# A decoder layer on one core: the first data of the attention stage and of the last stage loaded in the stage before, and the cache values' product moved into a ring of four PSUM banks

## The chip, the cores and the metric

One Trainium2 chip, one core. The metric is the device time of one execution in microseconds (us), as a median over runs. One further execution was recorded by the profiler; its times are counted from the first instruction.

## What is computed

One inference step of one decoder layer, for a prompt of 2048 tokens and for 8 sequences of 4 new tokens with 8192 past positions each (64 pages of 128 in a paged pool). Width 1024, all in float32.

```
h = x + W_out . concat[ DilatedMix(qa,ka,va), DiffAttn(qb,kb,vb) ]     q/k/v from one projection of RMSNorm(x)
y = h + W_down . relu(W_up . RMSNorm(h))**2                            then a final RMSNorm

def diff_attention_core(q, k, v, valid, lam):
    sc = einsum('nqhce,nkhce->nhcqk', q, k) * e**-0.5
    a = softmax(where(valid, sc, -inf))
    return einsum('nhqk,nkhe->nqhe', a[:, :, 0] - lam * a[:, :, 1], v)
```

DilatedMix is, per head, three softmax branches over strided windows, merged by their denominators. `lam` is the exponential of two dot products of 64-vectors, their difference, and a constant. The new keys, values and the shifted windows are outputs too.

## The kernel before, in words

The program is three blocks, one after the other, with all engines meeting between them: `project` (normalisation, projection, rotation, and keys and queries stored transposed in DRAM), `attend` (all attention) and `mlp` (output projection, MLP, last norm).

**Order of work.** Every engine has its own program in each block, written out by hand, and runs it in order; semaphores join them. SP (the sync engine) issues nearly all loads and stores, POOL those of the cache values. A load that stands behind a wait on SP's queue waits too.

**`project`** goes twice (`h` = 0, 1) over 17 tiles of tokens (`it` 0 to 16; 16 is the tile of the new tokens). In `step`, for `h` = 1, SP loads the transposed input of the next tile (L221), then stores keys and values (L235), then `qT` and `kT` (L247).

**`attend`** interleaves two programs. `prompt()` walks units `u` (a tile of 128 queries of a head pair), each in parts `j`: `scores` puts a product in `s_ps`; `biased` on VectorE (DVE) adds a mask and takes the minimum; `exps` on ScalarE (ACT) exponentiates; `turn_keys` on TensorE (PE) transposes the probabilities into PSUM banks called `turn`; ACT or DVE copies them out; `product` multiplies them with the values. `scored(u)` says that scores run three or two units ahead. `decode()` walks 8 sequences with `NC` = 9 chunks each (8 of the paged cache, 1 of the window), a chunk being two halves `h` of four pages: `turn_cache` transposes the cached keys, four 128x128 blocks to one `turn` bank, and ACT (even `e`) or DVE (odd `e`) copies them to `kT`; `cache_scores` multiplies with the queries into `c_s`; on DVE `maxima` takes the row maximum and sets the shift; ACT exponentiates (`cache_exps`); `turn_prob` transposes; `cache_values` multiplies with the cached values; on DVE `add` adds that to `acc`. `together()` deals out decode steps over prompt steps by `PACE`, computed from costs of the steps; the costs are not touched by the change. Three halves of keys and of values fit on the chip (`HK`, `HV` = 3), and SP loads half h+3 when half h has been transposed.

**PSUM in `attend`**: eight banks. Two `s_ps`, three `turn` (`TURNS` = 3), `o_ps`, `c_s` and `c_o_ps`, which holds only the cache values' product. The `turn` banks are a ring: every use has a number, given out by `use(...)` in the order in which PE comes to them, and use n waits until use n-3 has been copied (`after_copy(pe, n - TURNS)`). `cache_values` waited only for its own last `add` (`co_added`).

**Start of `attend`** on SP: the page table; the first 128 columns of the keys and the queries of block 0 (`load_k(0, 0, P)`, `load_q(0, 0, P)`, four DMAs); the mask `bias_near`; the rest of the same block (four DMAs more); values; the second mask; class values; the four `lambda` vectors; then the first cache keys (`load_keys(0)`, `load_keys(1)`), block 1, and `load_keys(2)`; then `together`. DVE clears `q_rows`, waits for the vectors, multiplies and sums them, waits for ACT's exponential, and only then comes to `biased(0)`. At unit 3 of each group of eight, SP stores a small tensor `near` to DRAM, waits for it to land, and loads it back in another order (`near_across`, L872 and L880), which `distances` on DVE waits for.

**Start of `mlp`**: SP loads half of the first block of 128 columns of `w_out` (L1845), the attention output `mixT` of the first tokens (L1846, L1847), the other half of the columns (L1848), the differential heads' part of `mixT` (into `d_y`, L1817), input rows, gains, then column block 1 (`load_cols(1)`, L1801). ACT rounds each block of weights to `up_hi` (L2138, L2142, L2050), DVE subtracts to `up_lo`; both halves go into three products for each chunk (`columns`). `begin()` on PE: column block 0 with the dilated half, the heads' sums of squares, transposes of the input, column block 1 with the dilated half, then the rest.

Of the kernel before, what the change touches and what calls it, by code (L numbers as in the profile page):

```python
# [18 lines left out]
F32 = mybir.dt.float32  # L19
I32 = mybir.dt.int32  # L20
ALU = mybir.AluOpType
# [3 lines left out]
P = 128  # L25
# [45 lines left out]
def project(nc, io, keep):  # L71
# [14 lines left out]
    with ExitStack() as ctx:  # L86
# [9 lines left out]
        x = [sb(f"a_x{b}", [P, D]) for b in range(2)]  # L96
        xs = sb("a_xs", [P, D])
# [77 lines left out]
        with nc.Block() as block:  # L175
            @block.sync
            def _(sp):
# [15 lines left out]

                def prologue():
# [271 lines left out]

CH = 8
# [5 lines left out]
def attend(nc, io, keep):  # L473
# [8 lines left out]
    TURNS, WB, OB, QB, KB, VB, CB = 3, 4, 2, 2, 6, 5, 5  # L482
# [107 lines left out]
    turn_keys_no, turn_inv_no, turn_coef_no, turn_cache_no, turn_prob_no = {}, {}, {}, {}, {}  # L590
# [25 lines left out]
    def count_decode():  # L616
# [6 lines left out]
        for n in range(ND):  # L623
            for c in range(NC):
                yield
# [3 lines left out]
                yield from turns(chunk_after(n, c), range(2, 4))  # L629
                yield  # L630
# [4 lines left out]
    with ExitStack() as ctx:  # L635
# [3 lines left out]
        q_pair = [sb(f"b_q_pair{i}", [P, 2, 512], F32R) for i in range(QB)]  # L639
        q_swap = [sb(f"b_q_swap{i}", [P, 2, 512], F32R) for i in range(QB)]  # L640
        k_pair = sb("b_k_pair", [P, 2, KB, 512], F32R)
        v = [sb(f"b_v{i}", [P, 4, P]) for i in range(VB)]
        bias_near = sb("b_bias_near", [P, 2 * P])
        bias_class = sb("b_bias_class", [P, 4 * P])
# [19 lines left out]
        lam_rows = sb("b_lam_rows", [P, 4 * HD])  # L664
        lam_prod = sb("b_lam_prod", [P, 2, HD])
# [4 lines left out]
        ck = [sb(f"c_k{i}", [P, H, GW]) for i in range(HK)]  # L670
# [35 lines left out]
        cs_ps, co_ps = ps("c_s"), ps("c_o_ps")  # L706
# [5 lines left out]
        near_bias_in, far_bias_in = sem("b_near_bias_in"), sem("b_far_bias_in")  # L712
        first_in = sem("b_first_in")
# [24 lines left out]
        co_full, co_added, l_added = sem("c_o_full"), sem("c_o_added"), sem("c_l_added")  # L738
# [48 lines left out]

        FILL_AT = {4: 2, 12: 3, 18: 4}
# [9 lines left out]
        with nc.Block() as block:  # L798
# [22 lines left out]
            def _(sp):  # L821
                def load_q(n, at=0, end=512, landed=None):
                    if n >= 2 * NP * 4:
                        return
                    pair, cols = n // 4, slice(n % 4 * 512 + at, n % 4 * 512 + end)
                    landed = landed or q_in[n % QB]
                    whole = io["qT"][pair, :, :, cols].rearrange("(m d) f n -> (d f) m n", m=2)
                    sp.dma_start(q_pair[n % QB][:, :, at:end].bitcast(F32), whole).then_inc(landed, 16)
                    for f in range(2):
                        half = io["qT"][pair, :, 1 - f, cols].rearrange("(m d) n -> d m n", m=2)  # L830
                        sp.dma_start(q_swap[n % QB][f::2, :, at:end].bitcast(F32), half).then_inc(landed, 16)
# [1645 lines left out]
```

## Time and profile before

| what | us |
|---|---|
| median of 3 runs (lowest, highest) | 3727.57 (3727.4, 3733.72) |
| the profiled execution: its own time | 3721.39 |
| its span, first to last instruction | 3719.7 |
| PE busy | 3561.8 |
| DVE busy | 2205.0 |
| ACT busy | 1548.4 |

How to read it: busy is the time in which an engine had an instruction; the idle rest of PE is 158 us. In the rows below, a timeline row is start, duration, engine, line, operation, tiles, and in brackets the idle time of the engine just before with what ended it. SPq rows are the issue of a DMA, not its transfer. Block borders are near 631 us and 1990 us.

### The profile page before, as it was taken

How to read it: one execution, taken by the hardware profiler on the slowest of the kernel's cores; microseconds unless marked ns; L12 is line 12 of the kernel's file. 1: busy time of each engine (PE TensorE's matmuls, PEld its weight loads, DVE VectorE, ACT ScalarE, POOL GpSimd, SP SyncE). 2: the span in 40 equal slices, each digit the busy share in tenths (PEclk: the TensorE clock that was granted, in tenths of full speed). 3: DMA queues.
4: the chain of work that ended last, by engine and by line, in shares of the span. 5: the costliest groups of instructions: out<-in, count | busy, mean ns of one | idle time of the engine just before them, and what ended most of it. 6: DMA issues, size and time to landing. Idle time of an engine off the chain costs nothing. (4 is left out here: it accounts for less than half of the span.)

```text
span 3719.7 us, 67206 instructions
## 1 busy us (share of the span) xinstructions
PE 3561.8 (96%) x23274; PEld 3110.8 (84%) x23274; DVE 2205.0 (59%) x4715; ACT 1548.4 (42%) x2980; POOL 354.7 (10%) x668
## 2 busy tenths in 40 slices
PE   8999998899999999999898999999999999999998
PEld 7887885677777676777677999999999999999998
DVE  5443111455555666666675667666676757676665
ACT  3222111455555545445454444444354434444432
POOL 0000000122222222222220000000000000000000
PEclk9999999899999999999999999999999999999999
DMA  6556444898988979787874655365465546554552
GB/s 216 170 170 208 144 144 141 277 318 273 314 278 285 321 239 315 239 298 254 273 255 132 199 168 173 120 222 164 125 198 188 159 129 194 169 169 131 186 161 92
DMA packets 549420, 763.35 MB, mean 205 GB/s; under 512 B 51928, under 2 KB 362968, under 8 KB 547833
## 3 DMA queue, kind: packets, MB, share of 16 engines
q1 hardware_dynamic: 499769, 543.01, 46.2%
q0 software_dynamic: 48768, 216.05, 17.0%
q8 instruction: 174, 2.85, 0.3%
q14 instruction: 133, 1.09, 0.1%
q10 hardware_dynamic: 576, 0.35, 0.0%
HBM read 674.46 MB, written 151.65 MB: 222 GB/s over the span
## 5 line engine op out<-in xcount | busy, mean ns | idle before, releaser
L2279 DVE TENSOR_TENSOR d_y<-d_y,d_dps 128x416 f32<-128x416 f32 x640 | 370.2, 585 | 232.2 <-PE d_dps L1904 232.2
L1902 PE MATMUL d_dps<-d_u_hi,d_down_hi 128*128 128x416 f32 x1280 | 457.6, 357 | 11.7 <-DVE d_y L2279 11.7
L1904 PE MATMUL d_ups<-d_h_hi,d_up_lo 128*128 128x416 f32 x1280 | 451.8, 353 | 0.0
L1904 PE MATMUL d_dps<-d_u_hi,d_down_lo 128*128 128x416 f32 x1280 | 451.6, 353 | 0.0
L1902 PE MATMUL d_ups<-d_h_hi,d_up_hi 128*128 128x416 f32 x1280 | 449.9, 352 | 0.0
L1903 PE MATMUL d_dps<-d_u_lo,d_down_hi 128*128 128x416 f32 x1280 | 446.9, 349 | 0.0
L1903 PE MATMUL d_ups<-d_h_lo,d_up_hi 128*128 128x416 f32 x1280 | 446.7, 349 | 0.0
L806 POOL DMA_DIRECT2D c_v<-in_v_cache x512 | 275.7, 538 | 917.3 <-issue 917.3
L1157 PE MATMUL turn<-ident,c_k 128*128 128x128 f32 x2304 | 317.6, 280 | 27.2 <-DMA c_k<-in_k_cache 9.4
L446 PE MATMUL a_zps<-a_w_hi,a_xT_hi 128*128 128x512 f32 (+1 forms) x816 | 325.7, 399 | 2.1 <-DVE a_xT_lo L340 2.1
L448 PE MATMUL a_zps<-a_w_hi,a_xT_lo 128*128 128x512 f32 (+1 forms) x816 | 325.3, 399 | 0.0
L447 PE MATMUL a_zps<-a_w_lo,a_xT_hi 128*128 128x512 f32 (+1 forms) x816 | 322.5, 395 | 0.0
L1157 PEld LDWEIGHTS turn<-ident,c_k 128*128 128x128 f32 x2304 | 257.0, 143 | 64.0 <-issue 24.6
L2221 DVE TENSOR_TENSOR d_up_lo<-d_up_raw,d_up_hi 128x1024 fp32r<-128x1024 f32 x199 | 243.0, 1221 | 106.2 <-ACT d_up_hi L2050 106.1
L1539 DVE COPY c_kT<-turn 128x512 f32<-128x512 f32 x288 | 197.6, 690 | 159.2 <-PE turn L1157 158.0
L1050 PE MATMUL b_s<-b_k_pair,b_q_pair 128*128 128x256 f32 (+3 forms) x616 | 240.0, 398 | 32.1 <-DVE b_part L1432 12.3
L2056 ACT CAST d_down_hi<-d_down_raw 128x2048 fp32r<-128x2048 f32 x80 | 152.6, 1908 | 266.6 <-PE d_dps L1904 246.3
L296 ACT COPY a_z<-a_zps 128x512 f32<-128x512 f32 (+1 forms) x102 | 59.7, 586 | 477.9 <-PE a_zps L448 477.9
L1902 PEld LDWEIGHTS d_dps<-d_u_hi,d_down_hi 128*128 128x128 f32 x1280 | 240.3, 188 | 19.2 <-DVE d_y L2279 15.1
L2050 ACT CAST d_up_hi<-d_up_raw 128x1024 fp32r<-128x1024 f32 x199 | 207.3, 1042 | 101.8 <-PE d_ups L1904 88.4
L1903 PEld LDWEIGHTS d_dps<-d_u_lo,d_down_hi 128*128 128x128 f32 x1280 | 240.6, 188 | 6.3 <-issue 2.6
L1903 PEld LDWEIGHTS d_ups<-d_h_lo,d_up_hi 128*128 128x128 f32 x1280 | 240.4, 188 | 4.8 <-issue 0.8
(221 smaller groups left out, 6631.9 us busy)
## 6 DMA issues: line engine op xcount, KB each, us to landing
c_k<-in_k_cache SPq DMA_DIRECT2D x512, 256.0 KB, 4.2
c_v<-in_v_cache POOLq DMA_DIRECT2D x512, 256.0 KB, 4.8
d_up_raw<-in_w_up SPq DMA_DIRECT2D x160, 512.0 KB, 4.3
d_down_raw<-in_w_down SPq DMA_DIRECT2D x80, 1024.0 KB, 5.4
out_ka_win<-in_ka_state POOLq DMA_DIRECT2D x32, 832.0 KB, 5.6
out_va_win<-in_va_state POOLq DMA_DIRECT2D x32, 832.0 KB, 5.2
d_up_raw<-in_w_out SPq DMA_DIRECT2D x39, 512.0 KB, 4.2
b_k_pair<-kT SPq DMA_DIRECT2D x31, 512.0 KB, 7.7
```

The source lines that it names most:

```text
L446: nc.tensor.matmul(dst, x_hi, w_hi[i][:, c, :], start=(c == 0), stop=False)
L447: nc.tensor.matmul(dst, x_hi, w_lo[i][:, c, :], start=False, stop=False)
L448: m = nc.tensor.matmul(dst, x_lo, w_hi[i][:, c, :], start=False, stop=(c == KC - 1))
L806: eng.dma_start(dst[:, g, :], io[src[0]][bass.ds(page, 1)].rearrange("o p d -> (o p) d")).then_inc(landed, 16)
L1050: ins = nc.tensor.matmul(s_ps[mp][:, at:at + cols], rows, keys, start=(i == 0), stop=(i == 1))
L1157: ins = nc.tensor.transpose(turn[n % TURNS][:, g * P:(g + 1) * P], ck[h % HK][:, g, p * P:(p + 1) * P], keep["ident"][:])
L1902: nc.tensor.matmul(dst, w_hi, x_hi, start=first, stop=False)
L1903: nc.tensor.matmul(dst, w_hi, x_lo, start=False, stop=False)
L1904: return nc.tensor.matmul(dst, w_lo, x_hi, start=False, stop=last)
L2050: nc.scalar.copy(up_hi[n % UB][:], up_raw[n % 2][:]).then_inc(up_hi_ready, 1)
L2221: nc.vector.tensor_tensor(up_lo[n % UB][:], up_raw[n % 2][:], up_hi[n % UB][:].bitcast(F32), ALU.subtract).then_inc(up_lo_ready, 1)
L2279: nc.vector.tensor_tensor(part, part, d_ps[k % DB][:, 0:W], ALU.add).then_inc(d_used, 1)
```

## The change

1. `project`, SP, at `h` = 1, `it` = 15: ahead of the input loads of the last tile it waits for the stores of the tiles before, then loads the first 128 key columns, the whole query block 0 (512 columns, straight and swapped) and `bias_near` into tensors that outlive the blocks. 2. `attend` starts with `load_k(0)` alone; the first scores read `first_k`. 3. The lambda work of DVE and ACT moves to units 1 and 2. 4. The block `w_out` columns 0 and the dilated half of `mixT` for the first tokens are loaded near the end of `attend`, and ACT and DVE round and subtract the columns there. 5. `TURNS` is 4, `c_o_ps` is gone, the cache values' product takes a number of the ring, and DVE runs `add` before `maxima`. 6. Several tensors share their place on chip.

```diff
@@ project, SP
+                def first_loads():
+                    pairs = lambda name, cols: io[name][0, :, :, cols].rearrange("(m d) f n -> (d f) m n", m=2)
+                    sp.dma_start(keep["first_k"][:].bitcast(F32), pairs("kT", slice(0, P))).then_inc(keep["first_in"], 16)
+                    sp.dma_start(keep["q_pair"][:].bitcast(F32), pairs("qT", slice(0, 512))).then_inc(keep["first_in"], 16)
+                    for f in range(2):
+                        half = io["qT"][0, :, 1 - f, 0:512].rearrange("(m d) n -> d m n", m=2)
+                        sp.dma_start(keep["q_swap"][f::2].bitcast(F32), half).then_inc(keep["first_in"], 16)
+                    sp.wait_ge(x_turned, 2 * NTT)
+                    sp.dma_start(keep["lead"][:, 0:2 * P], io["bias_near"]).then_inc(keep["first_in"], 16)
...
+                    if isinstance(it, int) and h and it == NT - 1:
+                        sp.wait_ge(stored[0], 1 + 96 * (NT - 1) + 16 * 2 * ND)
+                        sp.wait_ge(stored[1], 1 + 96 * NT)
+                        first_loads()
@@ attend
-    TURNS, WB, OB, QB, KB, VB, CB = 3, 4, 2, 2, 6, 5, 5
+    TURNS, WB, OB, QB, KB, VB, CB = 4, 4, 2, 2, 6, 5, 5
...
             for c in range(NC):
+                if c:
+                    use(turn_value_no, (n, c - 1), 1)
                 yield
                 yield from turns(chunk_after(n, c), range(0, 2))
                 use(turn_prob_no, (n, c), 0)
                 yield
                 yield from turns(chunk_after(n, c), range(2, 4))
+                if c == NC - 1:
+                    use(turn_value_no, (n, c), 1)
...
-        cs_ps, co_ps = ps("c_s"), ps("c_o_ps")
+        cs_ps = ps("c_s")
...
+                def load_first_mix():
+                    for i in range(OB):
+                        sp.wait_ge(o_out[i], 16 * NDIL // OB)
+                    sp.dma_start(keep["loads"][:, 0:NP * MLP_W].rearrange("p (c n) -> p c n", c=NP),
+                                 io["mixT"][0:NP, :, 0:MLP_W].rearrange("c p n -> p c n")).then_inc(keep["first_mix_in"], 16)
+
+                def load_first_cols():
+                    sp.wait_ge(o_copied, NDIL)
+                    sp.dma_start(keep["lead"][:, :].rearrange("p (c n) -> p c n", c=KC), io["w_out"].rearrange(
+                        "(c p) n -> p c n", p=P)[:, :, 0:P]).then_inc(keep["cols_ready"], 16)
...
+                            if j == 0 and u == NU - 12:
+                                load_first_cols()
...
                                 if h + HK < 2 * NCH:
                                     sp.wait_ge(turned, turn_cache_no[(*which, e)] + 1)
                                     load_keys(h + HK)
+                                elif h % HK == 0:
+                                    sp.wait_ge(turned, turn_cache_no[(*which, e)] + 1)
+                                    load_first_mix()
...
                 sp.dma_start(table[:], io["page_table"]).then_inc(table_in, 16)
-                load_k(0, 0, P, first_in)
-                load_q(0, 0, P, first_in)
-                sp.dma_start(bias_near[:], io["bias_near"]).then_inc(near_bias_in, 16)
-                load_k(0, P)
-                load_q(0, P)
+                load_k(0)
                 load_v(0)
...
-                            pool.wait_ge(co_full, n * NC + c + 1)
+                            pool.wait_ge(turned, turn_value_no[n, c] + 1)
...
-                        pe.wait_ge(first_in, 16 * 4)
+                        pe.wait_ge(keep["first_in"], 16 * 5)
...
-                    wait(pe, co_added, i)
+                    t = turn_value_no[n, c]
+                    after_copy(pe, t - TURNS)
+                    values = turn[t % TURNS]
...
+                            if u == LAMBDA_AT[0]:
+                                act.wait_ge(lam_ready, 1)
+                                nc.scalar.activation(lam_exp[:], lam_sum[:], ACT.Exp).then_inc(lam_ready, 1)
...
+                            if j == 0 and u == NU - 3:
+                                act.wait_ge(keep["cols_ready"], 16)
+                                act.wait_ge(s_full, 2 * part0[NU - 4])
+                                nc.scalar.copy(keep["q_pair"][:].rearrange("p m n -> p (m n)"),
+                                               keep["lead"][:]).then_inc(keep["cols_ready"], 1)
...
+                            if u in LAMBDA_AT:
+                                (lambda_sums, lambda_rest)[LAMBDA_AT.index(u)]()
...
+                            if j == 0 and u == NU - 2:
+                                dve.wait_ge(keep["cols_ready"], 17)
+                                nc.vector.tensor_tensor(
+                                    keep["q_swap"][:].rearrange("p m n -> p (m n)"), keep["lead"][:],
+                                    keep["q_pair"][:].rearrange("p m n -> p (m n)").bitcast(F32),
+                                    ALU.subtract).then_inc(keep["cols_ready"], 1)
...
                             closing = c == NC - 1
-                            maxima(n, c)
                             if c:
                                 add(n, c - 1)
+                            maxima(n, c)
@@ mlp
-                first_cols = io["w_out"].rearrange("(c p) n -> p c n", p=P)[:, :, 0:P]
-                sp.dma_start(up_raw[0][:, 0:NP], first_cols[:, 0:NP]).then_inc(first_cols_in, 16)
-                sp.dma_start(mix[:, 0, :], io["mixT"][0, :, 0:W]).then_inc(first_mix_in, 16)
-                sp.dma_start(mix[:, 1:NP, :], io["mixT"][1:NP, :, 0:W].rearrange("c p n -> p c n")).then_inc(mix_in, 16)
-                sp.dma_start(up_raw[0][:, NP:KC], first_cols[:, NP:KC]).then_inc(up_in[0], 16)
                 load_mix(0, 1)
                 load_x(0, 0)
...
-                act.wait_ge(first_cols_in, 16)
-                nc.scalar.copy(up_hi[0][:, 0:NP], up_raw[0][:, 0:NP]).then_inc(up_hi_ready, 1)
                 for c in range(NP):
                     mix_cast(0, c)
-                act.wait_ge(up_in[0], 16)
-                nc.scalar.copy(up_hi[0][:, NP:KC], up_raw[0][:, NP:KC]).then_inc(up_hi_ready, 1)
```

## Rows read from the trace of the kernel before

**Rows 1.** The page: busy times, one costly group, one load with its median landing.

```profile
PE 3561.8 (96%) x23274; PEld 3110.8 (84%) x23274; DVE 2205.0 (59%) x4715; ACT 1548.4 (42%) x2980; POOL 354.7 (10%) x668
...
L2221 DVE TENSOR_TENSOR d_up_lo<-d_up_raw,d_up_hi 128x1024 fp32r<-128x1024 f32 x199 | 243.0, 1221 | 106.2 <-ACT d_up_hi L2050 106.1
...
d_up_raw<-in_w_out SPq DMA_DIRECT2D x39, 512.0 KB, 4.2
```

**Rows 2.** Windows: stretch, length, busy of PE, PEld, DVE, ACT, POOL, clock, DMA share, GB/s.

```profile
665.00:1985.00 1320.00, 1230.82 (x11253) 942.88 (x11249) 818.66 (x2461) 675.11 (x1640) 302.20 (x558) 0.99 0.83 276
```

**Rows 3.** Timeline, start of the attention block.

```profile
631.84 0.40 SPq L838 DMA_DIRECT2D b_k_pair<-kT  x1
...
634.76 0.43 SPq L838 DMA_DIRECT2D b_k_pair<-kT  x1
635.23 0.47 SPq L828 DMA_DIRECT2D b_q_pair<-qT  x1
...
637.05 2.02 SPq L851 DMA_DIRECT2D b_v<-out_va_p  x4
...
641.86 8.00 SPq L806 DMA_DIRECT2D c_k<-in_k_cache  x8
646.13 0.29 DVE L1392 TENSOR_TENSOR b_lam_prod<-b_lam_rows 128x128 f32<-128x128 f32 x1 [13.40 <-DMA b_lam_rows<-in_lambdas]
...
647.84 0.55 PE L1050 MATMUL b_s<-b_k_pair,b_q_pair 128*128 128x256 f32 x1 [10.71 <-DVE b_near L1432]
```

**Rows 4.** Timeline, 660 to 710 us of the attention block.

```profile
660.20 0.44 SPq L872 DMA_DIRECT2D near<-b_near  x1
...
670.65 2.58 SPq L880 DMA_DIRECT2D b_both<-near  x4
...
674.62 0.17 DVE L1473 TENSOR_TENSOR b_least<-b_both 128x8 f32<-128x8 f32 x1 [4.84 <-DMA b_both<-near]
...
705.42 2.10 PE L1157 MATMUL turn<-ident,c_k 128*128 128x128 f32 x16
```

**Rows 5.** Timeline, end of the projection block: the last tile's input loads and first product.

```profile
597.17 0.76 SPq L221 DMA_DIRECT2D a_xT_hi<-xT  x1
...
611.74 0.47 PE L446 MATMUL a_zps<-a_w_hi,a_xT_hi 128*32 128x512 f32 x1
```

**Rows 6.** DMA issues, 585 to 630 us: count, size each, median us to landing.

```profile
a_xT_lo<-xT SPq DMA_DIRECT2D x1, 128.0 KB, 3.4
```

**Rows 7.** Timeline, start of the last block.

```profile
1990.42 0.39 SPq L1845 DMA_DIRECT2D d_up_raw<-in_w_out  x1
...
1992.40 0.51 SPq L1817 DMA_DIRECT2D d_y<-mixT  x1
...
1996.50 0.43 SPq L1801 DMA_DIRECT2D d_up_raw<-in_w_out  x1
...
1997.07 0.68 PE L1902 MATMUL d_ups<-d_mix_hi,d_up_hi 128*128 128x416 f32 x1 [10.10 <-DVE d_mix_lo L2197]
...
2006.27 1.04 ACT L2050 CAST d_up_hi<-d_up_raw 128x1024 fp32r<-128x1024 f32 x1 [2.75 <-DMA d_up_raw<-in_w_out]
...
2008.69 0.71 PE L1902 MATMUL d_ups<-d_mix_hi,d_up_hi 128*128 128x416 f32 x1 [3.74 <-DVE d_up_lo L2221]
```

**Rows 8.** Waits of PE, 665 to 1985 us: us in total, times, longest.

```profile
PE turn L1157 <- DVE c_kT L1539: 8.3, 12, 2.3
PE turn L1157 <- ACT c_kT L1339: 6.5, 10, 2.7
PE turn L1183 <- ACT b_wT L1284: 3.8, 5, 1.5
PE turn L1065 <- DVE c_kT L1539: 3.1, 7, 0.9
```

**Rows 9.** Groups of DVE, 665 to 1985 us: busy, mean ns, idle before and its releasers.

```profile
L1579 DVE SCALAR_TENSOR_TENSOR c_acc<-c_acc,c_alpha,c_o_ps 128x512 f32<-128x512 f32 x56 | 41.5, 741 | 0.2 <-issue 0.2
...
L1554 DVE TENSOR_REDUCE c_chunk_max<-c_s 128x1 f32<-128x256 f32 (+1 forms) x56 | 23.8, 424 | 135.2 <-PE c_s L1172 134.9
```

More of the change, by code:

```diff
@@ L95, in project @@
         sin = sb("a_sin", [P, NTT, ROT])
-        x = [sb(f"a_x{b}", [P, D]) for b in range(2)]
-        xs = sb("a_xs", [P, D])
+        x = [keep["loads"][:, b * D:(b + 1) * D] for b in range(2)]
+        xs = keep["lead"]
         xT = sb("a_xT", [P, KC, P])
@@ L461, in _ @@
                 phase(prologue, step)(pe)
+MLP_W = 416
 CH = 8
@@ L638, in attend @@
         sem = lambda n: ctx.enter_context(nc.semaphore(n))
-        q_pair = [sb(f"b_q_pair{i}", [P, 2, 512], F32R) for i in range(QB)]
-        q_swap = [sb(f"b_q_swap{i}", [P, 2, 512], F32R) for i in range(QB)]
+        q_pair = [keep["q_pair"]] + [sb(f"b_q_pair{i}", [P, 2, 512], F32R) for i in range(1, QB)]
+        q_swap = [keep["q_swap"]] + [sb(f"b_q_swap{i}", [P, 2, 512], F32R) for i in range(1, QB)]
         k_pair = sb("b_k_pair", [P, 2, KB, 512], F32R)
         v = [sb(f"b_v{i}", [P, 4, P]) for i in range(VB)]
-        bias_near = sb("b_bias_near", [P, 2 * P])
-        bias_class = sb("b_bias_class", [P, 4 * P])
+        bias_near = keep["lead"][:, 0:2 * P]
+        bias_class = keep["lead"][:, 4 * P:8 * P]
         bias_causal = sb("b_bias_causal", [P, S // 2])
@@ L669, in attend @@
         table = sb("c_table", [1, ND * PAGES], I32)
-        ck = [sb(f"c_k{i}", [P, H, GW]) for i in range(HK)]
+        ck = [keep["loads"][:, :].rearrange("p (g n) -> p g n", g=H)] + [sb(f"c_k{i}", [P, H, GW]) for i in range(1, HK)]
         cv = [sb(f"c_v{i}", [P, H, GW]) for i in range(HV)]
@@ L1721, in mlp @@
         u_lo = [sb(f"d_u_lo{i}", [P, NF, W], F32R) for i in range(2)]
-        mix = sb("d_mix", [P, NP, W])
+        mix = keep["loads"][:, 0:NP * W].rearrange("p (c n) -> p c n", c=NP)
         y = [sb(f"d_y{i}", [P, KC, W]) for i in range(2)]
@@ L1730, in mlp @@
         squares = sb("d_squares", [P, W])
-        per_token = sb("d_per_token", [P, W])
+        per_token = keep["sT"][:, 0:W]
         root = squares
-        own_sum = sb("d_own_sum", [TT, 2, 4])
-        gain_mlp, gain_head = sb("d_gain_mlp", [P, KC]), sb("d_gain_head", [P, 1])
+        small = keep["loads"][:, NP * W:2 * D]
+        ones, gain_mlp, gain_head, eps = small[:, 0:P], small[:, P:P + KC], small[:, P + 8:P + 9], small[:, P + 16:P + 18]
+        own_sum = small[0:TT, P + 24:P + 32].rearrange("p (a b) -> p a b", a=2)
         gain_last = sb("d_gain_last", [P, D])
-        ones = sb("d_ones", [P, P])
-        eps = sb("d_eps", [P, 2])
         u_ps = [ps(f"d_ups{i}") for i in range(2)]
@@ L1775, in mlp @@
         vec = sem("d_vec")
-        split = lambda n: n + 2
         out_no = lambda b, c: b * CG + c
@@ L1796, in load_cols @@
                         return
-                    wait(sp, up_lo_ready, split(n - 2) if n >= 2 else 0)
+                    if n == 2:
+                        sp.wait_ge(keep["cols_ready"], 18)
+                    else:
+                        wait(sp, up_lo_ready, n - 2)
                     b, s = n // CG, n % CG
@@ L1908, in columns @@
                 def columns(n, a_hi, a_lo, ready=None, chunks=range(KC)):
-                    pe.wait_ge(up_lo_ready, split(n) - (n == 0 and chunks[-1] < NP))
+                    if n == 0:
+                        pe.wait_ge(keep["cols_ready"], 18)
+                    else:
+                        pe.wait_ge(up_lo_ready, n)
                     for c in chunks:
```

123 lines of the change are left out of this document (64 added, 59 removed).

## The prediction, as put on record before the changed kernel ran

> **What bounds the kernel now.** I read the page first: PE is busy 3561.8 us of the span of 3719.7 [rows 1], so all that an edit can win is in the 158 us in which PE stands. Then the windows: in the 1320 us of attention away from its two borders PE is busy 1230.8 [rows 2], so 89 us of the idle time lie inside attention, spread thin, at a clock of 0.99; most of the rest lies at the borders. Then the timelines of the two borders, for what ends each wait: at the first, PE does one pair of scores and then stands 10.71 us for DVE, which had stood 13.40 us for the lambda vectors, the last of the small loads in SP's queue [rows 3]; at the second, PE stands 10.10 us until the first input is loaded and split, and again 3.74 us until column block 1 is [rows 7]. Last the waits of PE inside attention: those of a transpose for an earlier copy out of a `turn` bank are 8.3 + 6.5 + 3.8 + 3.1 = 21.7 us in 34 waits, 0.64 us each [rows 8]. So there are three places, and I cost each by what ends last there.
>
> **First border.** What looks free is the 10.71 us. With the first scores' data on chip and lambda moved behind `biased(1)`, PE and DVE start with the block; the second unit then waits for `load_k(0)`, issued at 631.84 as the first piece is now. That it lands some 5 us on is my estimate, from 4.2 us for another 512 KB load [rows 1]; that gives 637, against 647.84 now: 10.8 us. But the compute side isn't what limits the next stretch. SP issues without a wait from 631.84 to 660.20, where `near` goes out right behind the cache keys; SP can reload it only at 670.65, after it has landed, and DVE stands 4.84 us for it until 674.62 [rows 4]. If PE and DVE are 10.8 us early, they stand longer there. So this border is worth what SP's queue gets shorter: the small key and query pieces and `bias_near` take from 631.84 to 634.76, `load_k(0)` takes the place of the second key load, and the rest of the queries takes from 635.23 to 637.05 [rows 3]: 2.92 + 1.82 = 4.7 us. The 1.15 MB that leave the queue keep the DMAs no busier than now, so `near` should land as long after its issue as it does. I take **-4.7 us**; the bounds are 0 (if `near` lands when it does now, whenever it is issued) and -10.8.
>
> **What it costs in the projection.** Five DMAs now stand ahead of the last tile's two input loads. These were issued at 597.17 and the tile's first product runs at 611.74 [rows 5], a slack of 14.6 us. The new wait is for the stores of tile 14, issued just before 597.17; with 3.4 us to landing [rows 6] it ends near 600.6. The five issues take what the same ones took in the next block, 2.9 us, so the input loads go out from 603.5 to 605.3. Behind 1.3 MB at the 276 GB/s of rows 2 (4.7 us from 601.5) they land by 606.2 + 3.4 = 609.6. That is 2.1 us before PE wants them: cost **0**, at worst +2 if the cover fails. The stores queued behind them (keys of tile 15) are nobody's input until the block ends 20 us later.
>
> **Second border.** The 10.10 us until the first product shrink to the time of one cast and one subtraction, about 5 us less; but this again is not what ends last. PE's next stop is column block 1, whose load is issued at 1996.50, lands at 2006.27 (9.8 us), and is rounded and split by 2008.69 [rows 7]. With the four loads gone, SP issues everything behind them 1992.40 - 1990.42 = 1.98 us sooner, so this one at 1994.5. Its 9.8 us to landing are a backlog: 1.34 MB of those ahead of it leave. By rows 2's rate that is 4.9 us of transfer, so it lands 1.98 to 6.9 us sooner; it can't be sooner than 1994.5 + 4.2 = 1998.7 [rows 1], which would be 7.6. I take 2000, **-6.2 us**, bounds -2.0 and -7.6. ACT and DVE work behind it is the same as now, and PE's work ahead of it (block 0's products, the heads' sums, the input's transposes) starts 5 us sooner, so it is done by then. The bounds come from the same two kinds of row.
> The Trainium skill puts a DMA at about 2.0 us plus its bytes at 436 GB/s (DMA: Bandwidth & Descriptors, Anatomy of one DMA; it measured that on GpSimd's path). By that the load would need 3.2 us, and the border would be worth 8.6 us; the trace's 9.8 us, and even its median of 4.2, say otherwise, and a backlog is what the formula leaves out.
>
> **What it costs at the end of attention.** ACT gets one 128x1024 cast, 1.04 us [rows 7], DVE one subtraction, 1.22 us [rows 1], SP two loads with a wait each for things long done. ACT is busy 51% and DVE 62% of that stretch [rows 2], so each falls into idle time with a fair chance: I take **+0.3**, at most +2.3. Lambda's five small operations at units 1 and 2 fall where DVE is ahead of SP's chain: 0. If that cover went, they would cost their own 1 us.
>
> **PSUM.** The four-bank ring lets PE go one use further before it waits. One use is four transposes, 2.10 / 4 = 0.53 us [rows 4], against a mean wait of 0.64. So up to 34 x 0.53 = 18 us could go. Not all will: a bank more does not make the copying engine faster, and where DVE is behind by two long operations the wait comes back at the next use. In a stretch without a values' product the ring is deeper by one; with one in it, it is as deep as before. I take a bit over a third, 7 us. DVE's `add` (0.74 us [rows 9]) moves ahead of `maxima`, into the time in which DVE stands for the scores, 134.9 / 56 = 2.4 us a chunk. So `maxima` isn't later, and the copies behind it on DVE are 0.74 us sooner; PE waits for DVE's copies only 19 times [rows 8], so 1 us. POOL waits for the same product under another name: 0. Queued behind the one wait that is new, of `cache_values` for the use four before it, are the scores of the chunk; that copy is four uses old, so 0. Together **-8 us**, bounds 0 and -18.
>
> **Sum.** -4.7 + 0 - 6.2 + 0.3 - 8 = -18.6 us. Against the profiled execution's 3721.4 that is 3702.8; the median of the runs is 6.2 us above it, and I give the forecast against the median: 3727.6 - 18.6 = **3709.0**.
>
> **Rivals.** *The bank wins nothing* (0.22): waits shift from the bank to the copying engine. For it: in the second half DVE feeds both the masks and half the copies. Against: 34 waits end with a copy. Time 3727.6 - 10.6 = 3717.0. The Trainium skill reports for one kernel that double buffering in PSUM gave no further gain once the loop was right (TensorE: Matmul & The Clock Gate, HAM oscillation); by that, this case. The rows differ in that PE is seen standing for a bank.
> *The first border gives its whole 10.8* (0.10): `near` lands soon after it is ready, for instance because the backlog is gone. Against: SP's order is fixed. Time 3702.9.
> *The second border gives only the 1.98 us* (0.08): the backlog is the rate of small packets, not bytes. Time 3713.2.
> *Slower* (0.05): DVE comes late to a chunk, and `add` ahead of `maxima` then delays the shift, ACT's exponential and PE's transpose of it. It decides once DVE reaches `add` so late that the scores are already there, and costs up to 0.74 us a chunk; all 64 chunks with such an add, and no gain of the bank: 47.4 - 10.6 = +36.8, 3764.4. Against: DVE stands for the scores 2.4 us on average. It takes 25 such chunks to undo the forecast, 35 to be slower by the bound.
> The forecast itself: 0.55.
>
> **How the numbers follow.** A measurement here can tell about 0.2% (7.5 us) from nothing. Below 3720.1 lie the forecast, both border cases and most of the first rival: 0.86. Within the bound, if two parts come out at their low bounds: 0.10; slower 0.04. The range runs from -30.3 (bank 18, second border 7.6, first 4.7), 3697.3, to about -7 (bank 0, and the second border down to between 2 and 3), so 3697 to 3720; it holds the first three rivals.
>
> **What would show it.** In the profile after: PE's second pair of scores near 637 and DVE's lambda row without its 13.40; `near` issued about 655.5 and `b_both` about 666, DVE standing some 10 us for it instead of 4.84; no wait of PE before the last tile's product in the projection. At the second border PE's idle time before its first product near 5, column block 1 cast at about the border + 9.6 us instead of 15.9. Inside: the four kinds of rows 8 with 14 us or less, and no wait of DVE's `maxima` on anything but the scores. I am wrong if `near` goes out as late as now, if the ring's waits stay above 18 us, or if waits for the probabilities' transpose appear.

## The result, and the profile after

The changed kernel takes 3687.9 us (median of 4 runs, 3685.6 to 3692.1), the kernel before 3727.5 on the same chip: ratio 0.9895, 95% interval 0.9883 to 0.9907, some 39 us faster. Forecast were 3709.0 and 3697 to 3720, that is -18.6 us. A second set of runs gave 0.9883 (0.9865 to 0.9901); the mean of the two is 0.9889. The direction was right, the size less than half. By the profiled executions the difference is 3719.7 to 3690.4, 29.3 us of span; the profile of before lay 6 us under its median, that of after 4 us above, so I compare the profiles for places and the medians for sums.

PE's row of the page after, which has as many matmuls as in [rows 1]:

```profile
PE 3556.3 (96%) x23274; PEld 3118.1 (84%) x23274; DVE 2210.0 (60%) x4714; ACT 1545.2 (42%) x2979; POOL 354.8 (10%) x668
```

The changed kernel issues the same 23,274 matmuls, but PE is "busy" 5.5 us less. That is the first hint of what the prediction missed: busy time isn't constant work.

The timeline of the first border in the changed kernel, SP, PE and DVE rows together:

```profile
631.66 0.30 PE L1083 MATMUL b_s<-first_k,first_q_pair 128*128 128x128 f32 x1 [2.16 <-PEq L175]
...
636.11 0.58 PE L1083 MATMUL b_s<-b_k_pair,first_q_pair 128*128 128x256 f32 x1 [3.81 <-DMA b_k_pair<-kT]
...
655.80 0.43 SPq L891 DMA_DIRECT2D near<-b_near  x1
...
667.85 2.58 SPq L899 DMA_DIRECT2D b_both<-near  x4
...
671.94 0.17 DVE L1519 TENSOR_TENSOR b_least<-b_both 128x8 f32<-128x8 f32 x1 [12.76 <-DMA b_both<-near]
...
673.01 3.64 PE L1205 MATMUL c_s<-c_kT,c_q_rows 128*32 128x256 f32 x32 [12.30 <-issue]
```

PE reaches the second unit at 636.11 (forecast 637) and is 11.7 us ahead of [rows 3]. Then it gives nearly all of it back: DVE stands 12.76 us for `near` and PE 12.30 us behind DVE. `near` was issued at 655.80 (forecast 655.5), but was 12.0 us on its way, where it was 10.4 in [rows 4]. At the first chunk's exponential the changed kernel is 2.7 us ahead. The next long wait of PE, for cache keys, takes most of that; first the row of before, then that of after:

```profile
731.03 3.67 PE L1157 MATMUL turn<-ident,c_k 128*128 128x128 f32 x16 [7.71 <-DMA c_k<-in_k_cache]
```

```profile
730.16 3.29 PE L1190 MATMUL turn<-ident,c_k 128*128 128x128 f32 x16 [10.27 <-DMA c_k<-in_k_cache]
```

Behind it PE is 0.9 us ahead. At the nineteenth chunk's exponential, 1024.5 us into the kernel before, the changed kernel is 1.0 us behind; the gain inside attention comes after that.

The projection's last tile, whose input loads now stand behind five DMAs:

```profile
603.60 0.67 SPq L236 DMA_DIRECT2D a_xT_lo<-xT  x1
...
611.87 0.47 PE L461 MATMUL a_zps<-a_w_hi,a_xT_hi 128*32 128x512 f32 x1
```

611.87 against 611.74 in [rows 5], with no idle time before it. The cover held.

The second border, timeline of the changed kernel:

```profile
1967.72 0.38 SPq L1875 DMA_DIRECT2D d_y<-mixT  x1
...
1969.04 0.69 PE L1955 MATMUL d_ups<-d_mix_hi,first_q_pair 128*128 128x416 f32 x1 [4.89 <-DVE d_mix_lo L2249]
...
1969.89 0.50 SPq L1859 DMA_DIRECT2D d_up_raw<-in_w_out  x1
...
1976.79 1.04 ACT L2106 CAST d_up_hi<-d_up_raw 128x1024 fp32r<-128x1024 f32 x1 [2.26 <-DMA d_up_raw<-in_w_out]
...
1979.21 0.71 PE L1955 MATMUL d_ups<-d_mix_hi,d_up_hi 128*128 128x416 f32 x1 [3.38 <-DVE d_up_lo L2273]
```

From the block's start to column block 1's first product it is 1979.21 - 1967.72 = 11.49 us; in [rows 7] it is 2008.69 - 1990.42 = 18.27. That is 6.8 us less (forecast 6.2), with the cast 9.1 us behind the start (forecast 9.6). But the block itself starts at 1967.72 instead of 1990.42: 22.7 us of the 29.3 come from attention. Away from its borders the change touches little there but PSUM and DVE's order.

PE's waits from 665 to 1961 us, after (us in total, times, longest):

```profile
PE c_s L1205 <- issue: 15.7, 5, 12.3
...
PE turn L1190 <- DMA c_k<-in_k_cache: 10.3, 1, 10.3
...
PE turn L1190 <- ACT b_wT L1319: 2.2, 3, 1.3
PE turn L1190 <- ACT c_kT L1382: 1.7, 2, 1.1
PE turn L1098 <- DVE c_kT L1593: 1.6, 1, 1.6
```

Of the four kinds of [rows 8], 21.7 us, none has more than 1.7 us left; the largest wait for a copy out of a bank is now another, with 2.2 us. The wait for the cache keys' load has stayed, and the one marked "issue", 12.3 us of it at the first border, has grown.

### The profile page after: what moved, and what is told of

Its sections match the earlier page's. It is cut to its first block and busy times, and to the rows that moved or that the text cites. A ratio compares the mean times of both kernels' runs of the same rounds, so it can differ in the third digit from the quotient of the medians.

```text
span 3690.4 us, 67204 instructions
## 1 busy us (share of the span) xinstructions
PE 3556.3 (96%) x23274; PEld 3118.1 (84%) x23274; DVE 2210.0 (60%) x4714; ACT 1545.2 (42%) x2979; POOL 354.8 (10%) x668
## 5 line engine op out<-in xcount | busy, mean ns | idle before, releaser
L1955 PE MATMUL d_dps<-d_u_hi,d_down_hi 128*128 128x416 f32 x1280 | 457.8, 358 | 11.3 <-DVE d_y L2331 11.3
L1957 PE MATMUL d_ups<-d_h_hi,d_up_lo 128*128 128x416 f32 x848 | 299.4, 353 | 0.0
L1955 PE MATMUL d_ups<-d_h_hi,d_up_hi 128*128 128x416 f32 x848 | 298.1, 352 | 0.0
L1956 PE MATMUL d_ups<-d_h_lo,d_up_hi 128*128 128x416 f32 x848 | 296.1, 349 | 0.0
L1957 PEld LDWEIGHTS d_dps<-d_u_hi,d_down_lo 128*128 128x128 f32 x1280 | 240.1, 188 | 1.6
L1190 PE MATMUL turn<-ident,c_k 128*128 128x128 f32 x1536 | 209.5, 279 | 12.9 <-DMA c_k<-in_k_cache 10.3
L1382 ACT COPY c_kT<-turn 128x512 f32<-128x512 f32 x288 | 168.4, 586 | 118.5 <-PE turn L1190 115.1
L2266 DVE TENSOR_TENSOR d_down_lo<-d_down_raw,d_down_hi 128x2048 fp32r<-128x2048 f32 x80 | 183.2, 2290 | 28.2 <-ACT d_down_hi L2112 27.9
L1190 PEld LDWEIGHTS turn<-ident,c_k 128*128 128x128 f32 x1536 | 174.0, 143 | 29.7 <-issue 14.1
L1136 PE MATMUL b_ops<-b_wT,b_v 128*128 128x128 f32 (+1 forms) x1584 | 193.2, 283 | 2.7 <-ACT b_wT L1319 2.7
```

The source lines that it names most:

```text
L1136: ins = nc.tensor.matmul(out_of(h), value_at(u, j, b)[:, h], wT[e % WB][:, to:to + P], start=(j == 0 and b == 0), stop=(j == n_parts(u) - ...
L1190: ins = nc.tensor.transpose(turn[n % TURNS][:, g * P:(g + 1) * P], ck[h % HK][:, g, p * P:(p + 1) * P], keep["ident"][:])
L1955: nc.tensor.matmul(dst, w_hi, x_hi, start=first, stop=False)
L1956: nc.tensor.matmul(dst, w_hi, x_lo, start=False, stop=False)
L1957: return nc.tensor.matmul(dst, w_lo, x_hi, start=False, stop=last)
L2266: nc.vector.tensor_tensor(down_lo[g % 2][:], down_raw[:], down_hi[g % 2][:].bitcast(F32), ALU.subtract).then_inc(down_lo_ready, 1)
```

## The experiments

Twelve runs in three groups, each group on one chip and with the kernel before beside it. The ratios have intervals of some 0.001 to 0.002 to each side, 4 to 7 us, so single parts of 3 to 6 us are read from the traces, and the times alone don't prove them.

| kernel | group | ratio to before | interval | us against before |
|---|---|---|---|---|
| seams | 1 | 0.9981 | 0.9969 to 0.9993 | -7 |
| psum | 1 | 0.9911 | 0.9898 to 0.9924 | -33 |
| ring_only | 1 | 0.9926 | 0.9913 to 0.9938 | -28 |
| order_only | 1 | 0.9986 | 0.9977 to 0.9995 | -5 |
| near_early | 2 | 0.9867 | 0.9850 to 0.9885 | -50 |
| near_before | 2 | 1.0003 | 0.9993 to 1.0013 | +1 |
| ring3 | 2 | 0.9963 | 0.9948 to 0.9977 | -14 |
| seam2_off | 2 | 0.9895 | 0.9879 to 0.9911 | -39 |
| seam2_again | 3 | 0.9899 | 0.9879 to 0.9919 | -38 |
| seam1_off | 3 | 0.9896 | 0.9879 to 0.9914 | -39 |
| after_again | 3 | 0.9883 | 0.9865 to 0.9901 | -44 |
| seam2_off_near | 3 | 0.9886 | 0.9868 to 0.9904 | -42 |

(The last column is the ratio's distance from 1, times 3727. `after_again` is the changed kernel and `seam2_again` is `seam2_off`, each a second time.)

**The change in four pieces.** Theory A: the ring was undersized in the forecast, the borders are about right. Rival B: the borders give more than forecast.

`seams` is the changed kernel with the PSUM layout and DVE's order of before:

```
-    TURNS, WB, OB, QB, KB, VB, CB = 4, 4, 2, 2, 6, 5, 5
+    TURNS, WB, OB, QB, KB, VB, CB = 3, 4, 2, 2, 6, 5, 5
...
-                    t = turn_value_no[n, c]
-                    after_copy(pe, t - TURNS)
-                    values = turn[t % TURNS]
+                    wait(pe, co_added, i)
```

> The changed kernel with the old PSUM layout (three turn banks, a bank of its own for the cache values' product) and the old order of maxima and add; both borders as changed. Theory A (the ring is what the prediction undersized; the borders are worth 2.7 and 6.8 us as the two traces show): 8 to 11 us faster than before, ratio 0.9970 to 0.9978, waits for turn copies as before, about 22 us. Theory B (the borders bring more than they show there, because attention then runs in another phase against its loads): 20 us or more faster.

`psum` is the kernel before with both, `ring_only` with the ring alone, `order_only` with the order alone:

```
-                            maxima(n, c)
                             if c:
                                 add(n, c - 1)
+                            maxima(n, c)
```

> The kernel before with only the PSUM part: four turn banks with the values' product in the ring, add ahead of maxima; borders as before. Theory A: 18 to 24 us faster, nearly all between 1220 us and the end of attention, waits for turn copies down from 22 us to 7. Theory B: 8 us or less faster. If seams and psum add up to clearly less or more than the whole change (-39.6 by the medians), the parts interact.

> The kernel before with four turn banks and the values' product in the ring, but maxima ahead of add as before. Theory A1 (the bank does it): within 4 us of psum, 15 to 22 us faster than before. Theory A2 (the order of add and maxima does it): under 8 us faster.

> The kernel before with add ahead of maxima on DVE and nothing else. Theory A1: 0 to 4 us faster (the prediction gave it 1). Theory A2: 12 us or more faster, with PE's waits for DVE's copies of kT well below 11 us.

The parts add up: -7 (seams) and -33 (psum) make the -40 of the whole, and -28 and -5 make the -33. Theory B is out. Theory A holds in kind, and four of its sizes were missed. `psum` was to bring 18 to 24 us and brought 33 (28 to 38). `ring_only` was to bring 15 to 22 and lie within 4 of `psum`; it brought 28 (23 to 32) and lies 6 away. `order_only` was to bring 0 to 4 and brought 5 (2 to 9). `seams` at 0.9981 lies just outside 0.9970 to 0.9978, though its interval takes that in, and its median is 11.3 us below that of before. The single profiles give 26.5, 18.0, 7.5 and 7.3 us of span for the four.

So the ring is worth 28 us where I took 7 (18 by the spans), the order 5 where I took 1, and the seams 7 where I took 10.6; the intervals are 3 to 5 us to each side. That nearly all of the PSUM part comes late held: `psum` is 2.0 us ahead of before at the nineteenth chunk's exponential and 25.3 at the last. In the profile of `seams` the two borders are unequal. It is 5.8 us ahead of before at the first chunk's exponential, but 0.7 at the last, and the second border then brings 6.9.

**Is it the fourth bank, or the sharing?** `ring3` is the changed kernel with one bank fewer and one left empty:

```
-    TURNS, WB, OB, QB, KB, VB, CB = 4, 4, 2, 2, 6, 5, 5
+    TURNS, WB, OB, QB, KB, VB, CB = 3, 4, 2, 2, 6, 5, 5
```

> The changed kernel with TURNS = 3: the values' product still takes its banks from the ring, but the ring has the three banks that it had before, and one bank of PSUM is unused. Theory A1 (the number of banks in the ring is what paid): PE's waits for copies, 8 us with four banks and 24 with three and the values apart, are 24 or more, and all of the 27 us of the ring are lost, 3 to 15 more for the values' uses: ratio 0.997 to 1.001. Rival S (it is the sharing: the values' product no longer waits for the add of the chunk before): most of the 27 us are kept, ratio 0.990 to 0.992.

0.9963 against the mean of 0.9889 for the changed kernel: the fourth bank is worth 28 us in this form too. What is left, -14, is about what `seams` and `order_only` give together (-7 and -5), so that the values' product sits in the ring costs or wins nothing that can be seen. The extra loss that A1 expected for the values' uses didn't come, so the ratio lies just below A1's 0.997, and far from S's 0.992.

The waits of `ring3`, 665 to 1979 us, PE's and its weight loads' (PEld):

```profile
PE turn L1190 <- DVE c_kT L1593: 7.4, 11, 2.3
PE turn L1216 <- ACT b_wT L1319: 3.9, 5, 1.6
PE turn L1190 <- ACT c_kT L1382: 3.6, 8, 1.1
...
PEld turn L1190 <- DVE c_kT L1593: 14.1, 23, 2.6
PEld turn L1190 <- ACT c_kT L1382: 9.7, 24, 1.3
```

PEld's waits in the kernel before, 665 to 1985 us:

```profile
PEld turn L1157 <- DVE c_kT L1539: 15.2, 24, 2.6
PEld turn L1157 <- ACT c_kT L1339: 9.6, 23, 1.3
```

and in `psum`, 665 to 1960 us:

```profile
PEld turn L1161 <- ACT c_kT L1345: 3.9, 4, 2.5
PEld turn L1161 <- DVE c_kT L1545: 1.0, 4, 0.4
```

Three banks: 24 to 25 us in 47 waits; four banks: 5 us in 8. PE's own rows name 22 of those waits ahead of key transposes [rows 8], its weight loads 47. The other waits end within the time that the profile gives the last matmul before them: a 128x128 transpose is shown 0.27 to 0.28 us long, but the 16 of [rows 4] take 2.10 us, 0.13 each. A stall shorter than the difference leaves PE "busy".

The size of this can be had from the records of PE: for every two matmuls in a row, the time between their starts, less the value that the fastest tenth of such times stays under for the first one's shape, less the idle time shown between them. What is left is stall that counts as busy time, and a part that has nothing to do with waits; that this part is about the same in all kernels is assumed. Between PE's first matmul behind 665 us and its last of attention, us:

| kernel | banks in the ring | idle time of PE | hidden, all | hidden, ahead of key transposes |
|---|---|---|---|---|
| before | 3 | 89.2 | 446.1 | 41.3 |
| ring3 | 3 | 80.5 | 440.7 | 42.0 |
| ring_only | 4 | 79.8 | 428.1 | 30.4 |
| psum | 4 | 76.1 | 429.0 | 31.2 |
| after | 4 | 70.2 | 428.3 | 32.4 |

(The last two columns are of the stretches at the full clock.) From before to `psum` the hidden part falls by 17.1 us, the idle time by 13.1. Ahead of key transposes it falls by 10.1 us. The 39 waits that the weight loads have fewer explain at most some 5.5 of these, at 0.14 us each, so the rest are stalls too short for either row of waits. That they too are waits for a bank is argued from where they lie and from `ring3`, which has them again. The windows of attention say it too, PE's busy time behind the length (665 to 1979 in `ring3`, 665 to 1960 in `psum`):

```profile
665.00:1979.00 1314.00, 1224.77 (x11184) 937.97 (x11185) 825.29 (x2452) 671.47 (x1626) 301.51 (x555) 0.98 0.84 277
```

```profile
665.00:1960.00 1295.00, 1218.85 (x11236) 946.19 (x11234) 824.85 (x2460) 670.31 (x1636) 302.52 (x559) 0.98 0.85 282
```

52 matmuls more in 5.9 us less of busy time: 108.5 ns each with four banks and 109.5 with three, where [rows 2] has 109.4.

**What bounds the stretch behind the first border?** `near_early` is the changed kernel with `near`'s first store ahead of half 2 of the cache keys:

```
                 load_keys(1)
+                sp.wait_ge(exp_done, 2 * 4)
+                sp.dma_start(io["near"][0], near[0][:].rearrange("p t m k -> p (t m k)")).then_inc(near_out, 16)
                 load_k(1)
```

> The changed kernel, with the store of the first near rows issued between the cache keys of halves 1 and 2 (behind load_keys(1)) and no longer behind load_keys(2). Theory N: the chain near store, reload, DVE's b_least bounds the stretch behind the first border, and it starts late only because SP is busy issuing: the store goes out at about 645.5 instead of 655.8, the reload near 656 to 658 instead of 667.85, PE's 12.3 us of idle at 673 shrink to 2 or less, and 8 to 11 us come off: ratio 0.9866 to 0.9874 to the kernel before, where the changed kernel has 0.9895. Rival M: the landing is set by the backlog of the DMA queues, not by when the store is issued, or the lead is eaten by the wait for the cache keys at about 1000 us: within 2 us of the changed kernel, ratio 0.989 to 0.990.

Its timeline:

```profile
645.09 0.43 SPq L1002 DMA_DIRECT2D near<-b_near  x1
...
655.85 2.59 SPq L899 DMA_DIRECT2D b_both<-near  x4
...
667.30 0.17 DVE L1521 TENSOR_TENSOR b_least<-b_both 128x8 f32<-128x8 f32 x1 [8.98 <-DMA b_both<-near]
...
668.38 3.64 PE L1207 MATMUL c_s<-c_kT,c_q_rows 128*32 128x256 f32 x32 [8.51 <-issue]
```

The store goes out 10.7 us earlier and SP reloads at 655.85, when it comes to it, 12.0 us earlier. But the reload, which was there by 671.94 - 667.85 = 4.1 us before, now takes 11.4. DVE gets it 4.6 us earlier, not 12, and PE still stands 8.51 us, where theory N had 2 or less. The time of each transfer from issue to landing says where the delay went, first in the changed kernel, then in near_early:

```profile
b_both<-near SPq DMA_DIRECT2D x4, 2.0 KB, 2.1
near<-b_near SPq DMA_DIRECT2D x1, 8.0 KB, 12.0
```

```profile
b_both<-near SPq DMA_DIRECT2D x4, 2.0 KB, 8.5
near<-b_near SPq DMA_DIRECT2D x1, 8.0 KB, 2.9
```

Issued ahead of half 2 of the cache keys the store lands in 2.9 us, and now the reload stands right behind these four loads and waits in its place. All fourteen profiles agree. In the eleven whose store goes out right behind the four key loads it lands after 8.3 to 12.2 us, and the pieces of the reload after 1.9 to 3.4. In the three with the store ahead of them (near_early, near_before, seam2_off_near) it lands after 1.4 to 4.1 us, and the pieces of the reload after 5.9 to 9.6.

So the chain over `near` is the bound, as theory N says, and the place behind the key loads takes a good half of what the earlier issue gives, as M says: each had a part. Moving the reload ahead of these keys too was not tried. near_early has the lowest ratio of the study, 0.0022 or 8 us below the changed kernel's mean, but its interval overlaps that of `after_again`; by the last chunk's exponential its profile is 6.4 and 4.0 us ahead of the changed kernel's two.

`near_before` makes the same move in the kernel before.

> The kernel before, with the same move of the first near store to behind load_keys(1). Theory N: near goes out at about 649 (behind the first four exps, which end later here) instead of 660.2, and the 4.84 us that DVE stands for it are gone: 3 to 5 us off, ratio 0.9987 to 0.9992. Rival M: none of it: ratio 0.9997 to 1.0003.

Ratio 1.0003. Its timeline shows why:

```profile
654.47 0.33 SPq L969 DMA_DIRECT2D near<-b_near  x1
...
667.31 0.44 PE L1052 MATMUL b_s<-b_k_pair,b_q_pair 128*128 128x128 f32 x1 [4.97 <-issue]
...
677.79 0.17 DVE L1475 TENSOR_TENSOR b_least<-b_both 128x8 f32<-128x8 f32 x1 [4.22 <-DMA b_both<-near]
```

Here the exponentials end later, so SP stands in its new wait until 654.47, with the next keys and queries queued behind it, and PE then stands 4.97 us. The store lands after 1.4 us, but SP comes to the reload only at 668.63, right behind the four key loads, and from there to `b_least` it is 9.2 us instead of 4.0 [rows 4]. So `b_least` runs at 677.79, later than 674.62. The expectation had `near` at about 649, and had not asked what stands behind the wait.

**Each border by itself.** `seam2_off` takes the last block's first loads and the casts of its first column block back into the last block:

```
-                            if j == 0 and u == NU - 12:
-                                load_first_cols()
...
-                                elif h % HK == 0:
-                                    load_first_mix()
```

> The changed kernel, with the loads of the last block's first column block and first mix, and the two casts of the column block, issued by the last block itself and no longer in attention. Theory A (the second border gives about the 6.8 us that the two profiles show, nothing inside attention): PE's column block 1 starts 17 to 19 us behind the block's start instead of 11.5, the end of attention moves by less than 1 us, 6 to 8 us are lost: ratio 0.9911 to 0.9917. Rival C: the two loads and casts inside attention cost it some us, so that the border is worth less than it shows: 0 to 4 us lost, ratio 0.9895 to 0.9906.

> seam2_off a second time. Theory D: again about 24 us times (1 - clock), with none at 845 and 1000, and the ratio again 0.9885 to 0.9905. Theory E (its equality with the changed kernel was its execution's luck, the second border is worth what it shows): the ratio is 0.9905 to 0.9917.

`seam1_off` issues `first_loads` in attention, ahead of `load_k(0)`:

```
-                        first_loads()
...
+                sp.dma_start(keep["first_k"][:].bitcast(F32), pairs("kT", slice(0, P))).then_inc(keep["first_in"], 16)
+                sp.dma_start(keep["q_pair"][:].bitcast(F32), pairs("qT", slice(0, 512))).then_inc(keep["first_in"], 16)
...
+                sp.dma_start(keep["lead"][:, 0:2 * P], io["bias_near"]).then_inc(keep["first_in"], 16)
                 load_k(0)
```

> The changed kernel with the first block of loads (first keys, first queries, bias_near) issued by attention itself, ahead of load_k(0), and not in the projection; lambda stays behind the second unit. Theory A (both borders give, and the first gives what SP's queue gets shorter): SP's queue is 2.9 us longer again, near goes out some 3 us later than 655.8, the time is 3 to 6 us above the changed kernel: ratio 0.9903 to 0.9911. Rival F (the first border's whole gain is the lambda vectors' move, which this keeps): within 1.5 us of the changed kernel. Rival G (the first border is worth all of the seams' 7 to 9 us): 7 to 9 us above, ratio 0.9914 to 0.992.

> The changed kernel itself, a second time, with another profile. Theory D (the stretches at a granted clock of 0.5 to 0.9 inside attention fall where they do by the build): the profile again has some 34 us times (1 - clock) between 660 and 1960 us, and dips at 845 and 1000. Theory E (they fall by the execution): another sum and other places, anywhere from 19 to 34. The time: ratio 0.988 to 0.991 by both.

The first time `seam2_off` equalled the changed kernel (0.9895 each, in different groups), which is C's span and not A's. The second time, in one group with the changed kernel, it was at 0.9899 against 0.9883, 6 us slower, as the trace says: from its block's start to column block 1's first product it is 1971.99 - 1954.85 = 17.14 us (11.49 in the changed kernel).

```profile
1954.85 0.39 SPq L1886 DMA_DIRECT2D lead<-in_w_out  x1
...
1971.99 0.46 PE L1943 MATMUL d_ups<-d_mix_hi,d_up_hi 128*128 128x416 f32 x1 [3.44 <-DVE d_up_lo L2264]
```

The two intervals overlap, so the second border's 6 us are what the traces and one pair of times agree on, not what the times prove. `seam2_again`'s 0.9899 lies in theory D's span, not in E's, but against the changed kernel of its own group it is where A had it.

`seam1_off` settles less. Its timeline:

```profile
639.87 0.47 PE L1086 MATMUL b_s<-first_k,first_q_pair 128*128 128x128 f32 x1 [10.47 <-DMA lead<-in_bias_near]
...
675.11 3.64 PE L1208 MATMUL c_s<-c_kT,c_q_rows 128*32 128x256 f32 x32 [11.52 <-issue]
```

PE starts 8.2 us later than in the changed kernel, but `near` goes out only 2.0 us later, at 657.76 (theory A had 3), and the first product with cache keys is 2.1 and 3.1 us later than in the changed kernel's two profiles. That much supports the chain over SP's queue. The end doesn't: by the times `seam1_off` is 5 us above the changed kernel of its group, but 0.9896 lies below A's 0.9903 to 0.9911, and its profile is 9.8 and 6.4 us shorter than the changed kernel's two. So whether the first border's loads are worth A's 3 to 6 us or, as F has it, nothing isn't shown.

`seam2_off_near` was tried as a faster kernel:

> Both edits at once: near_early's store ahead of half 2 of the cache keys, and the last block's first loads and casts back in the last block. If the second border costs nothing net to undo and near_early's 9 us stand by themselves: ratio 0.9865 to 0.988, the same as near_early. If the border is worth 6 us: 0.9883 to 0.9889.

0.9886: not faster than near_early (0.9867). It lies in the span for a border worth 6 us, but its interval takes in most of the other one too.

**Why equal kernels differ.** The profile of `seam2_off` starts its last block at 1954.85, the changed kernel at 1967.72, though the first thing that the edit moves is a load issued at 1796. The two executions part before that: at the tenth chunk's exponential `seam2_off` is 5.7 us ahead, at the nineteenth 9.7.
```profile
1000.00:1010.00 10.00, 6.67 (x36) 3.27 (x36) 2.69 (x6) 1.82 (x8) 0.56 (x1) 0.66 0.92 265
```

The clock falls at 1002.6, while PE stands: a wait of 3.33 us for `c_lw`, a small result of DVE, ends at 1003.95. The fourteen profiles differ in this wait. In six PE stood 0.9 to 1.8 us for it, and the clock stayed up between 980 and 1020 us. In seven it stood 2.3 to 3.6 us, and the clock fell within 1.5 us of the wait's end. In the eighth with a long wait (`seam2_again`, 2.3 us) it fell 16 us later. No edit changed that wait by itself, so the two go together, but that the wait is the cause isn't shown.

By the measure of the expectations, the time times (1 - clock) from 660 to 1960 us, the changed kernel has 34.1 and 29.0, `seam2_off` 24.3 and 20.9, of which 3.8 and 2.1 already belong to the second border, before 18.8, `psum` 23.9, near_early 32.1. Of the places, the fall near 1000 is in both profiles of the changed kernel and that at 845 in only one; `seam2_off` has neither in its first profile and one at 1014 to 1017 in its second. Theory D had sums and places repeat with the build, E had them differ between executions; neither is shown.

## Why the prediction was wrong

- **First border, -4.7: the chain was right, what it is worth in the end isn't shown.** Second pair of scores at 636.11, `near` out at 655.80, DVE standing 12.8 us for it: all as written. At the first chunk's exponential the changed kernel leads by 2.7 us (3.7 in the second profile), and at the nineteenth it is 1.0 us behind and 0.3 ahead; in `seams` 5.8 us of lead become 0.7. The prediction followed the lead to `near` and no further. That `near` lands as long after its issue as now held only roughly: 12.0 and 10.9 us in the changed kernel's profiles, 10.4 before, but two profiles of `seam2_off` have 11.2 and 8.3, so this is within what one kernel scatters. By the Trainium skill (DMA: Bandwidth & Descriptors, Anatomy of one DMA) an estimate for 8 KB would be some 2.0 us; the trace has 12.0 for it right behind the cache keys, and 2.9 ahead of them in near_early.
- **Projection, 0: right.** 611.87 against 611.74.
- **Second border, -6.2: right in its sum, in part by luck.** 6.8 in the trace, 6 in the one comparison within a group. Of the two parts one was too small and one too large: column block 1 is issued 2.2 us behind the block's start instead of 6.1, so 3.9 us sooner where I had 2.0, and lands within 6.9 us instead of 9.8, 2.9 us sooner where I had 4.2.
- **End of attention, +0.3: fits.** From the last chunk's exponential to the block's start the changed kernel loses 1.7 us of its lead in one profile and 0.1 in the other, within the +2.3 of the bound.
- **PSUM, -8 with a bound of -18: the step that failed.** It measured -33 (ring -28, order -5). Two things in it were wrong. First, the count: "34 waits of mean 0.64" took PE's idle rows for all waits. Of the 30.2 us by which `psum` cuts attention's stalls in the traces, 17.1 were in time that the profile calls busy. The weight loads' waits, one filter away, showed 47 waits for key copies where I counted 22. Second, the choice of "a bit over a third" because waits would come back at the next use. They mostly don't: of PE's idle time for copies out of a bank, 23.6 us over all kinds, 8.1 are left in `psum`. And the bound of -18 was none, as it was worked out from the 34 visible waits only; the range's low end of 3697 rested on it.
- **The order, -1 in it:** 19 visible waits for DVE's copies had the same fault. -5, interval -2 to -9.
- **The sum.** -18.6 with the two PSUM terms at their measured values instead of -8 is -18.6 + 8 - 33 = -43.6, against 3727.6 - 3687.9 = 39.7, and 41 by the mean ratio. One term carries nearly all of the error; the 2 to 4 us that are then too many could be the first border's, but lie within the intervals.
- **Rivals.** "The bank wins nothing", to which I gave 0.22, more than to any other rival, went the wrong way from the forecast. The rule behind it, that double buffering in PSUM gave no further gain (TensorE: Matmul & The Clock Gate, HAM oscillation in the Trainium skill), doesn't carry over to this kernel: ring_only has 0.9926. The rows already said so, as the text noted. No rival had the bank above its bound, though a forecast of a third of a bound invites one at the whole of it. The first border's full 10.8 needed `near` early; even near_early, which issues it 10.7 us sooner, has PE only 4.6 us further at the first product with cache keys.
- **What isn't settled.** From before to `psum` 13.1 us of idle time and 17.1 of hidden stall went, 30.2 in all, while attention got 25.3 shorter: 7.3 us more of stall stand in its low-clock stretches (25.1, before 17.8), and 2.5 us less are the matmuls themselves at their fastest. The changed kernel has 34.1 us of stall there. Whether the clock falls more often because PE is faster between its waits, or by chance, no experiment held apart. And psum's -33 by the ratio is 6.5 more than the 26.5 of its two spans, about the scatter of single executions.

## What to carry to other kernels

Where an engine's instructions overlap, idle rows understate its stalls: before sizing a ring, read the waits of the weight loads too, and compare the busy time of equal counts. A ring's gain is bounded by all waits on it, hidden ones included, and here the fourth buffer took away two thirds of what was seen for copies (15.5 of 23.6 us), and about as much again of what wasn't. A lead won at a border lasts only as far as the next transfer that is queued. Moving that one ahead pays only if what it waits for is done by then, and if the next link of its chain doesn't take its place behind the same large loads.

## What was not expected of the hardware

- A transfer of 2 to 8 KB that is issued right behind four loads of cache keys lands after 6 to 12 us (`near`: 10.4 before, 12.0 after; a piece of its reload: 8.5 in near_early), and the same transfer elsewhere in SP's order after 1.4 to 4.1 us. The edits to the order show that the place does it; what in the queues makes it so, they don't.
- One build in two executions differed by 3.4 us of span (3690.4 and 3687.0) and by 10 us of time at the lower clock (68.3 and 58.0).
- TensorE's 128x128 transposes are shown some 0.27 us long and are issued some 0.13 us apart [rows 4], so up to about 0.14 us of each wait for a bank leaves no idle row.
